# Moving the attention transposes and products ahead of the recurrent and retention work in each step of a software-pipelined loop

## The edit

On TensorE `fT` and `fO` go right behind `fS`, ahead of the delta net and retention of the same step. On ScalarE the copies of `fT` and `fO` go ahead of those of `o` and `rO`. The retention tables are shifted: the scores by one step, two of the three products by one, and the last `rO` goes from step 6 to step 7. The end of the normalisation goes from step 8 to step 9 on both engines. VectorE's order within a step is otherwise as it was.

```diff
-RS = {0: (0, 0), 1: (0, 2), 3: (2, 0), 4: (2, 2)}
-RO = {2: (0, 1), 5: (2,), 6: (3,)}
+RS = {1: (0, 0), 2: (0, 2), 4: (2, 0), 5: (2, 2)}
+RO = {3: (0, 1), 6: (2,), 7: (3,)}
@@ TensorE
                         end(pe.matmul(two[i][:, t * P:w], ...), ("fS", k, i))
+                if 1 <= k <= NFOX:
+                    pr, t = FOX[k - 1]
+                    for i in range(2):
+                        name = ("fT", k - 1, i)
+                        pe.wait_ge(pf_ready, 2 * k - 1 + i)
+                        ...
+                if k >= 2:
+                    pr, t = FOX[k - 2]
+                    name = ("fO", k - 2)
+                    ...
                 if k in WS:
                 ...
                 for n in RO.get(k, ()):
                     ...
-                if 1 <= k <= NFOX:
-                    ... (the same fT)
-                if k >= 2:
-                    ... (the same fO)
@@ ScalarE
                         act.activation(Pf[k % 2][i][:, 0:w], Sx[k % 2][i][:, 0:w], ACT.Exp, ...)
-                if k in OO:
-                    ... (copy of o)
-                for n in RO.get(k, ()):
-                    ... (copy of rO)
                 if 1 <= k <= NFOX:
                     ... (copy of fT into PT)
                 if k >= 2:
                     ... (copy of fO into hHi)
-                if k == KSTEPS - 2:
+                if k in OO:
+                    ... (copy of o)
+                for n in RO.get(k, ()):
+                    ... (copy of rO)
+                if k == KSTEPS - 1:
 
                     act.wait_ge(ssr_done, 2)
```

More of the change, by code:

```diff
@@ L804, in _ @@
                         end(pe.matmul(two[i][:, t * P:w], maskb[:, P:2 * P], maskb[:, 0:P], start=False, stop=True), ("fS", k, i))
+                if 1 <= k <= NFOX:
[3 more added lines that the diff above has]
+                        pe.wait_ge(pf_ready, 2 * k - 1 + i)
+                        ps = begin(name)
+                        for j in range(t + 1):
+                            m = pe.transpose(ps[:, j * P:(j + 1) * P], Pf[(k - 1) % 2][i][:, j * P:(j + 1) * P], ident)
+                        end(m, name)
+                if k >= 2:
+                    pr, t = FOX[k - 2]
+                    name = ("fO", k - 2)
+                    for i in range(2):
+                        wait_read(pe, ("fT", k - 2, i))
+                    ps = begin(name)
+                    for j in range(t + 1):
+                        for i in range(2):
+                            h = 2 * pr + i
+                            m = pe.matmul(ps[i * HD:(i + 1) * HD, 0:P], fv[:, j, h * HD:(h + 1) * HD], PT[(k - 2) % 2][i][:, j, :],
+                                          start=(j == 0), stop=(j == t), skip_group_check=True)
+                    end(m, name)
                 if k in WS:
@@ L842, in _ @@
                                           rv[:, j, n * HD:(n + 1) * HD], start=(j == 0), stop=(j == t))
-                    end(m, name)
-                if 1 <= k <= NFOX:
[L845 to L852, removed]
-                if k >= 2:
[L854 to L863, removed]
                     end(m, name)
@@ L1207, in _ @@
                     act.activation(hHi[:, pr, t * P:(t + 1) * P], psum(name)[:, 0:P], ACT.Copy).then_inc(foxh_done, 1)
-                if k == KSTEPS - 2:
+                if k in OO:
+                    n = OO[k]
+                    name = ("o", n)
+                    wait_full(act, name)
+                    j = act.activation(kbg[:, n, :, :], psum(name)[:, :].rearrange("p (h n) -> p h n", h=NH), ACT.Copy)
+                    release(j, name)
+                for n in RO.get(k, ()):
+                    name = ("rO", n)
+                    wait_full(act, name)
+                    j = act.activation(oret[:, :, n * HD:(n + 1) * HD],
+                                       psum(name)[:, 0:T * HD].rearrange("p (t n) -> p t n", t=T), ACT.Copy)
+                    release(j, name)
+                if k == KSTEPS - 1:
                     act.wait_ge(ssr_done, 2)
```

## The program it belongs to

```python
# FoX: softmax attention with a forget gate, 4 heads of 64, blocks of 128 queries
logits = einsum("bhqd,bhkd->bhqk", q_blk, k) * scale + c_blk[..., None] - c[..., None, :]
o_fox  = einsum("bhqk,bhkd->bhqd", softmax(where(kpos <= qpos, logits, -inf)), v)
# Retention: 4 heads of 64, decayed scores without a softmax
scores = einsum("bhnid,bhnjd->bhnij", qc, kc) * dmat ; o_intra = einsum("bhnij,bhnjv->bhniv", scores, vc)
o_ret  = merge_heads(head_rms(o_intra + o_inter)) * silu(rg)
# Gated delta net: 4 heads of 128, a state passed from chunk to chunk
u = u0_i - w_i @ state ;  o = q_i @ state + attn_i @ u ;  state = state * exp(gl_i) + k_i.T @ u
o_gdn  = merge_heads(head_rms(o) * gdn_norm_w) * silu(gz)
mix    = concatenate([o_fox, o_ret, o_gdn]) @ w_out
```

## Baseline

| | |
|---|---|
| median of 3 runs | 676.24 us |
| the profiled execution's own time | 675.12 us |
| its span in the profile | 673.3 us |
| the loop, first `fS` to the last `fO` on TensorE | about 282.7 to 332.5 us |
| TensorE busy in 290 to 300, 300 to 310, 310 to 320, 320 to 330 us | 8.90, 9.49, 9.33, 8.61 us |
| TensorE busy in 330 to 340 us | 2.47 us |
| VectorE busy in 290 to 300, 300 to 310, 310 to 320, 320 to 330 us | 7.00, 6.79, 6.73, 6.26 us |
| granted TensorE clock in 280 to 330, 330 to 340, 340 to 350 us | 1.00, 0.75, 0.67 |

### Profiler output for the unedited kernel

The page is one execution under the profiler, slowest core; times in us unless marked ns, Lnnn a source line. Parts: engine busy times, 40 slices in busy tenths (PEclk is TensorE's granted clock), DMA queues, the critical chain, the costliest instruction groups (busy, mean ns, idle before and its releaser), DMA issues.

```text
span 673.3 us, 11973 instructions
## 1 busy us (share of the span) xinstructions
PE 580.1 (86%) x4912; PEld 453.0 (67%) x4912; DVE 243.0 (36%) x618; ACT 199.3 (30%) x428; POOL 173.3 (26%) x114
## 2 busy tenths in 40 slices
PE   2999999779999899989669993899999998777782
PEld 1997777579999888877559993565666654444440
DVE  4216334344223512267661116233233232222127
ACT  5444345422223352524523332011111111111113
POOL 1344244233266512400214320111211111111003
PEclk9899999989999999999969995799999999999997
DMA  8556883311112121000059929899999999999984
GB/s 318 166 174 184 56 256 98 90 32 34 53 44 65 33 64 63 2 1 1 1 145 361 408 93 383 331 406 419 419 420 420 418 420 418 420 421 418 420 336 198
DMA packets 53543, 151.64 MB, mean 225 GB/s; under 512 B 12543, under 2 KB 34863, under 8 KB 40944
## 3 DMA queue, kind: packets, MB, share of 16 engines
q1 hardware_dynamic: 48864, 142.69, 57.7%
q0 software_dynamic: 4560, 8.15, 3.3%
q10 hardware_dynamic: 64, 0.02, 0.0%
HBM read 142.70 MB, written 16.27 MB: 236 GB/s over the span
## 4 chain that ended last, share of the span: by engine, by line
PE 61%; DMA 13%; SPq 10%; DVE 8%; ACT 3%; issue 3%; POOL 2%; ACTq 0%; POOLq 0%; DVEq 0%
PE bank L686 26%; PE bank L708 8%; PE bank L958 5%; PE bank L993 5%; PE bank L973 5%; DMA w<-in_expert_w_dram 4%; SPq L579 4%; SPq L585 3%; DMA cbd<-small 3%; DMA raw<-in_w_in_dram 3%; SPq L582 2%; PE bank L928 2%; PE bank L942 2%; PE bank L841 1%; DMA yt<-yd 1%
## 5 line engine op out<-in xcount | busy, mean ns | idle before, releaser
L1283 POOL TENSOR_TENSOR wlo<-raw,whi 128x1024 fp32r<-128x1024 f32 (+1 forms) x38 | 91.1, 2399 | 196.7 <-ACT whi L1016 196.7
L686 PE MATMUL bank<-whi,hHi 128*128 128x256 f32 (+1 forms) x352 | 102.2, 290 | 3.2 <-DVE hLo L1676 1.8
L686 PE MATMUL bank<-wlo,hHi 128*128 128x256 f32 (+1 forms) x352 | 100.6, 286 | 0.0
L686 PE MATMUL bank<-whi,hLo 128*128 128x256 f32 (+1 forms) x352 | 100.5, 286 | 0.0
L1016 ACT ACTIVATE whi<-raw 128x1024 fp32r<-128x1024 f32 (+1 forms) x38 | 40.3, 1060 | 117.9 <-PE bank L686 110.3
L686 PEld LDWEIGHTS bank<-whi,hHi 128*128 128x128 f32 x352 | 68.0, 193 | 4.3 <-issue 2.0
L958 PE MATMUL bank<-w,xT 128*64 128x256 f32 x512 | 59.7, 386 | 9.7 <-issue 6.8
L686 PEld LDWEIGHTS bank<-wlo,hHi 128*128 128x128 f32 x352 | 67.9, 193 | 0.0
L686 PEld LDWEIGHTS bank<-whi,hLo 128*128 128x128 f32 x352 | 67.8, 193 | 0.0
L973 PE MATMUL bank<-w,xT 128*64 128x256 f32 x512 | 58.3, 380 | 7.4 <-DMA w<-in_expert_w_dram 7.4
L958 PEld LDWEIGHTS bank<-w,xT 128*64 128x64 f32 x512 | 39.0, 140 | 35.2 <-issue 19.2
(11 more groups left out here) (321 smaller groups left out, 873.2 us busy)
## 6 DMA issues: line engine op xcount, KB each, us to landing
w<-in_expert_w_dram SPq DMA_DIRECT2D x48, 2048.0 KB, 25.7
raw<-in_w_in_dram SPq DMA_DIRECT2D x24, 512.0 KB, 4.0
yd<-zt SPq DMA_DIRECT2D x8, 512.0 KB, 5.1
raw<-in_w_out_dram SPq DMA_DIRECT2D x8, 512.0 KB, 4.3
yt<-yd SPq DMA_DIRECT2D x4, 1024.0 KB, 9.5
raw<-in_w_in_dram SPq DMA_DIRECT2D x6, 520.0 KB, 7.3
X<-in_x_dram SPq DMA_DIRECT2D x4, 512.0 KB, 6.4
x<-in_x_dram SPq DMA_DIRECT2D x4, 512.0 KB, 5.1
```

Of the source, the lines that this page charges most:

```text
L686: m = pe.matmul(o, l, r, start=(kc == 0 and i == 0), stop=(kc == KC - 1 and i == 2), skip_group_check=True)
L1283: pool.tensor_tensor(wlo[g % 2][:, :, 0:w], raw[g % 3][:, :, 0:w], whi[g % 2][:, :, 0:w].bitcast(F32), ALU.subtract).then_inc(wlo_done, 1)
```

## Timing with the edit

New time over old: 1.0052, so slower.

| | before | after |
|---|---|---|
| median | 677.55 us (11 runs, 674.25 to 681.90) | 681.57 us (11 runs, 678.97 to 683.29) |
| ratio, 95% interval | | 1.0052, 1.0028 to 1.0078 |
| span of the profiled execution | 673.3 us | 679.3 us |
| loop: start of the first FoX scores to start of the last | 42.66 us (282.64 to 325.30) | 47.17 us (282.08 to 329.25) |
| tail: from there to the first transpose of `mix` | 14.99 us (to 340.29) | 16.43 us (to 345.68) |

The kernel is slower by half a per cent, some 3.5 us (0.0052 of 677.55), where the forecast's sum came to 1.1 us of gain and its time to 0.6 us. VectorE does the same work in the loop; TensorE stands idle 3.2 us more.

A forecast was written before the change was run, and what follows sets the result against it. TensorE, busy about nine tenths of a loop of about 50 us, was taken as the bound, through idle gaps and tail. Terms -2.5 - 1 - 2.2 + 4 + 0.6 gave -1.1 us: forecast 675.6 us, range 672.5 to 679.5.

The forecast's parts named there:

- the forecast's sum: Loop and tail together: -2.5 - 1 - 2.2 + 4 + 0.6 is -1.1 us, with a forecast time of 675.6 us.
- What is only reordered gives nothing back; what counts is idle gaps and the tail.: TensorE in the loop of about 50 us: reordered matmuls give nothing; its idle gaps and the tail behind the last scores count.
- Filling the gaps ahead of the product after `vb`: FoX's transposes and product fill most of TensorE's wait, some 2.5 us in loop step 3 and about 1 us in step 1.
- The last retention product leaves the loop: The last retention product, 2.18 us, moves behind the last scores, where TensorE would otherwise wait for the softmax.
- TensorE will wait for P: In the loop, scaled P comes 1.9 us behind the scores; about 1 us of stall in each of four steps, 4 us.
- The reduction behind the last hLo: In the tail, a reduction of 1.14 us goes behind the last hLo, about 0.6 us more before the mix transposes.
- a change within 1%: Whole kernel: time within 1% of before, chance 0.90.
- Its case for the other side: VectorE's place becomes a stall of 2 us or more in each step, time 684 us; slower by over 1%, chance 0.06.

## Afterwards

### Why the prediction was wrong

**The cause.** The new order on TensorE and ScalarE made the kernel slower. On top of the shifted tables it lengthened the loop (start of FoX's first scores to start of its last) from 39.81 to 45.55 us, 5.7 us, with the granted clock at 1.00 in both; with the tables shifted and the order left alone the time was 0.9978 of before (0.9948 to 1.0007), with the order changed and the tables left alone 1.0080 (1.0050 to 1.0110). Transposes and product of FoX, placed right behind the next scores, ask for what VectorE does last in its step: P scaled behind the retention writes, and a PSUM bank released by `hLo`, the subtraction with which VectorE reads FoX's product. With P scaled ahead of the state update and the retention writes, and nothing else changed, the loop took 42.24 us and the time was 1.0009 of before (0.9987 to 1.0031). So 3.3 of the 5.7 us came from the late scaling of P. The other 2.4 us are read from the waits and were not taken away: in that kernel TensorE waited 3.2 us for PSUM banks that VectorE released late, and when the retention writes were put off to the next step as well, the waits moved to other banks and the loop took 42.36 us. Whether they can be had back with this order stays open. TensorE's and ScalarE's orders were changed only together, so ScalarE's share was not measured; every wait that the view lists for TensorE in these loops names VectorE.

So work deep in VectorE's step held TensorE although VectorE was busy for only 28.65 of the 45.55 us. The Trainium skill, PSUM — Partial Sum Buffer, section Engine vs sequencer instructions, says that the queues of ScalarE, VectorE and GpSimd are strict FIFO and that matmuls start in program order; the trace agrees, as `Pf` never started ahead of a retention write that stood before it in the program.

**"What is only reordered gives nothing back; what counts is idle gaps and the tail."** Right as a way to look: TensorE's idle time in the loop went from 3.10 to 6.31 us, while VectorE's work stayed at 28.6 us.

**"Filling the gaps ahead of the product after `vb` gives 2.5 us in step 3 and 1 us in step 1."** Too large, and the wrong gap was taken for the large one. The chain of waits had VectorE's reductions and `vb` from 302.3 to 304.84, and this was read as a gap of TensorE. Its timeline shows it busy there with `wS` and the first retention scores, and waiting 0.48 us at the end:

```profile
302.19 1.11 PE L708 MATMUL bank<-St,kbg 128*128 128x128 f32 x8
303.23 1.13 PE L708 MATMUL bank<-rqT,rkT 64*128 64x512 f32 x4
304.84 0.92 PE L708 MATMUL bank<-rqT,rkT 64*128 64x384 f32 x4 [0.48 <-DVE vb L1610]
```

That wait and one of 1.89 us in step 1 make 2.4 us; 0.2 us was left after the change, and 0.8 us with the tables alone, so most of it needed no new order.

**"The last retention product leaves the loop, 2.2 us."** Right for the loop. With the tables alone the loop shrank by 2.85 us and TensorE's idle time in it by 1.3 us. The product and the idle time would make 3.5 us together; where the rest went was not traced. The prediction had counted 5.7 us of gain in all, and the tables gave half.

**"TensorE will wait for P, 1 us in each of four steps, 4 us in all."** The mechanism was right, and the waits for P measured 3.7 us in four places (0.44, 1.17, 0.59 and 1.48 us; the first in a step with no retention write ahead of P). The term was still too small. The second head's transposes waited another 0.9 us in three places, for the bank that `hLo` releases, and all 40 transposes kept TensorE busy for 7.0 us as against 6.0 with the tables alone. The term of 4 us measured 5.7.

**"The reduction behind the last hLo costs 0.6 us in the tail."** The tail lengthened by 1.4 us, of which 0.6 is what this step priced: TensorE stood idle between FoX's last product and the first transpose of `mix` for 7.82 us before and 8.46 us after. TensorE's last transposes of P and first transposes of `mix`, before:

```profile
329.14 0.66 PE L851 MATMUL bank<-CT,Pf 128*128 128x128 f32 x4 [1.01 <-DVE Pf L1646]
340.29 1.11 PE L870 MATMUL bank<-CT,mix 128*128 128x128 f32 x4 [7.82 <-DVE mix L1668]
```

and after:

```profile
334.29 1.04 PE L812 MATMUL bank<-CT,Pf 128*128 128x128 f32 x8
345.68 1.74 PE L870 MATMUL bank<-CT,mix 128*128 128x128 f32 x6 [8.46 <-DVE mix L1668]
```

The other 0.8 us the sum had put at nothing. The last retention product, moved there to fill a wait, takes longer than the wait (2.4 us as against 1.2): it put off the last transposes of P from 3.84 to 5.04 us behind the start of the last scores, and 0.4 us of that came back behind them. The tail took 14.99 us in all three kernels with the old tables and 16.2 to 16.4 in the four with the new ones; the tables and the place of the normalisation were moved only together, so the split is read from these times.

**The sum.** 5.7 for the order, less 2.85 for the tables, and 1.4 in the tail are 4.3 us, where -1.1 was summed: 1.7 us from the stalls, 2.85 from gains counted too high, 0.8 from the tail. The kernel with the change, profiled a second time without a fall of the clock, shows 4.34 us in loop and tail, and the medians 3.5 us with an interval of 1.9 to 5.3. The range ended at 679.5; before itself ran at 677.55 in the longer series, 1.3 us above the 676.24 from which the forecast was counted, but 1.0052 of 676.24 is 679.8 and lies outside as well. What the prediction had at 0.90, a change within 1%, came true even so. Its case for the other side, a stall of 2 us or more in each step and 684 us, was nearer in time, but its condition did not come about: the longest wait for P was 1.5 us, and one of the steps had none.

### What to carry to other kernels

A chain of waits that names another engine for 2.5 us is not an idle gap of 2.5 us on the engine of interest; take the gap from that engine's own timeline before it is counted as a gain. When the consumer of a pipelined loop is moved ahead of the filler work, look at what the producer's engine still has before it in its own order, and at which buffers of the ring it releases last: filler between a request and its answer is what hides both, and moving it away shows them all. A filler placed in a wait pays only up to the length of the wait; here 2.4 us of work went into about 1.2 us of wait, and most of the rest went on the chain.

### What the runs showed of the hardware

TensorE's granted clock is not fixed by the program's waits. The kernel with the change was profiled twice, with each wait of its loop the same to a tenth of a microsecond: once the clock stood at 0.50 in 294 to 296 us, half speed (1.2 of 2.4 GHz), about 2 us behind a wait of 1.17 us for P, and once, at a later time, it stayed at 1.00 throughout the loop, behind the same wait of 1.17 us. In the kernel before it stayed at 1.00 behind a wait of 1.89 us. Why it fell in one of them is not known. Where it fell it cost 1.6 us, nearly half of the loss that the medians show (3.5 us), so one profile can overstate or understate a change of this size. The Trainium skill, TensorE: Matmul & The Clock Gate, in Part 1: The HAM clock gate, says that the gate knows half and full speed alone, and that the number of slow matmuls at a kernel's start varies between runs of one kernel; both levels are seen here, and the variation is seen in the middle of a loop.

In the tail a tiny VectorE operation lasted as long as the GpSimd operation beside it. Timeline of the kernel after:

```profile
339.01 0.17 DVE L1657 TENSOR_TENSOR keep<-rqs 128x16 f32<-128x16 f32 x1
...
340.37 1.90 POOL L1343 TENSOR_TENSOR oret<-oret,keep 128x1024 f32<-128x1024 f32 x1 [3.43 <-DVE keep L1661]
340.43 1.86 DVE L1663 TENSOR_TENSOR keep<-keep,rqs 128x16 f32<-128x16 f32 x1
```

Both VectorE operations are products with 16 elements in a partition; the first, with GpSimd idle, took 0.17 us, and the second 1.86 us, with GpSimd begun 0.06 us earlier and ending beside it. The Trainium skill, SBUF — State Buffer, section Who interferes with whom, says that a VectorE instruction with two SBUF inputs contends with a GpSimd instruction that reads SBUF, and that the first to issue decides; the trace agrees. It is the same 1.9 us of the tail in the kernel before and after, and every kernel here has it.
